# Hybrid attention and pooling block on one core: keys of the first chunk copied earlier on Pool, and the last four row tiles finished one by one

**Profiler page.** How to read it: one execution, slowest core, us unless ns; L and a number is a source line. 1 busy time by engine, 2 the same in 40 slices (tenths; PEclk the granted TensorE clock), 3 DMA queues, 4 the chain that set the end, 5 groups by cost and what they waited for, 6 DMA issues and landing times.

```text
span 1261.3 us, 16835 instructions
## 1 busy us (share of the span) xinstructions
PE 1239.1 (98%) x6085; PEld 999.5 (79%) x6085; DVE 779.0 (62%) x1237; ACT 568.9 (45%) x1346; POOL 177.0 (14%) x178
## 2 busy tenths in 40 slices
PE   9999999899999999999999999999999999999996
PEld 9788888777777777888788888887777777788885
DVE  6553635457575756957776544436666676695757
ACT  6632222255454545433656322224555555434435
POOL 1154645500000001100011211111000000200000
PEclk9999999999999999999999999999999999999998
DMA  9525344401001111833252211111111011252333
GB/s 355 201 84 176 124 153 137 143 34 35 34 34 34 34 34 62 339 100 117 90 193 72 98 50 50 50 50 34 34 48 37 34 34 35 87 208 91 117 100 150
DMA packets 34137, 122.60 MB, mean 97 GB/s; under 512 B 3552, under 2 KB 3584, under 8 KB 34080
## 3 DMA queue, kind: packets, MB, share of 16 engines
q1 hardware_dynamic: 21392, 74.98, 17.5%
q0 software_dynamic: 12688, 46.83, 10.4%
HBM read 100.83 MB, written 20.97 MB: 97 GB/s over the span
## 4 chain that ended last, share of the span: by engine, by line
PE 92%; DVE 3%; ACT 2%; issue 1%; POOL 1%; DMA 1%; ACTq 0%; POOLq 0%; DVEq 0%
PE ps L1098 19%; PE ps L1099 19%; PE ps L1100 19%; PE ps L1339 7%; PE ps L1341 7%; PE ps L1340 7%; PE ps L1257 3%; PE ps L1312 3%; PE ps L1290 2%; PE ps L1313 1%; PE ps L1140 1%; PE ps L1109 1%; PE ps L1164 1%; PE ps L1147 1%; PE ps L1165 1%
## 5 line engine op out<-in xcount | busy, mean ns | idle before, releaser
L1098 PE MATMUL ps<-zh,wsplit 128*128 128x512 f32 x1072 | 422.9, 394 | 0.1
L1099 PE MATMUL ps<-zl,wsplit 128*128 128x512 f32 x1072 | 418.7, 391 | 0.0
L1100 PE MATMUL ps<-zh,wsplit 128*128 128x512 f32 x1072 | 418.3, 390 | 0.0
L762 DVE TENSOR_TENSOR wsplit<-wraw,wsplit 128x1024 fp32r<-128x1024 f32 x124 | 186.6, 1505 | 117.0 <-ACT wsplit L495 116.9
L1098 PEld LDWEIGHTS ps<-zh,wsplit 128*128 128x128 f32 x1072 | 201.6, 188 | 45.1 <-DVE wsplit L762 0.6
L1100 PEld LDWEIGHTS ps<-zh,wsplit 128*128 128x128 f32 x1072 | 201.6, 188 | 42.7
L1099 PEld LDWEIGHTS ps<-zl,wsplit 128*128 128x128 f32 x1072 | 201.7, 188 | 40.8
L495 ACT ACTIVATE wsplit<-wraw 128x1024 fp32r<-128x1024 f32 x124 | 132.4, 1068 | 157.9 <-PE ps L1341 149.0
L1339 PE MATMUL ps<-wsplit,gsh 128*128 128x512 f32 x448 | 174.7, 390 | 2.2 <-DVE gsl L1008 2.2
L1340 PE MATMUL ps<-wsplit,gsh 128*128 128x512 f32 x448 | 174.3, 389 | 0.0
L1341 PE MATMUL ps<-wsplit,gsl 128*128 128x512 f32 x440 | 171.2, 389 | 0.0
(11 more groups left out here) (158 smaller groups left out, 1415.1 us busy)
## 6 DMA issues: line engine op xcount, KB each, us to landing
wraw<-in_wa SPq DMA_DIRECT2D x36, 512.0 KB, 3.5
wraw<-wt SPq DMA_DIRECT2D x32, 512.0 KB, 3.2
wraw<-in_wq SPq DMA_DIRECT2D x24, 512.0 KB, 3.5
tq<-in_wq POOLq DMA_DIRECT2D x8, 1024.0 KB, 6.2
wt<-tq POOLq DMA_DIRECT2D x8, 1024.0 KB, 5.1
wraw<-wc SPq DMA_DIRECT2D x16, 512.0 KB, 3.2
wraw<-in_wb SPq DMA_DIRECT2D x16, 512.0 KB, 3.3
rows<-in_x POOLq DMA_DIRECT2D x16, 512.0 KB, 10.6
```

The source lines that it names most:

```text
L762: ve.tensor_tensor(wl[:, slot, 0:size], wraw[:, slot, 0:size], wh[:, slot, 0:size].bitcast(F32), ALU.subtract).then_inc(w_lo, 1)
L1098: te.matmul(ps[:, PB[bank], :], w_h, rhs_z(zh, tb, k), start=k == 0, stop=False)
L1099: te.matmul(ps[:, PB[bank], :], w_h, rhs_z(zl, tb, k), start=False, stop=False)
L1100: last = te.matmul(ps[:, PB[bank], :], w_l, rhs_z(zh, tb, k), start=False, stop=k == KT - 1)
```

**Timings so far.**

| what | value |
|---|---|
| median of 3 runs | 1264.59 us (1264.45 to 1267.05) |
| the profiled execution's own time | 1263.11 us |
| its span in the trace | 1261.3 us |
| granted TensorE clock, mean | 0.995 |
| TensorE matmuls busy | 1239.1 us, 98% |
| VectorE / ScalarE / Pool busy | 62% / 45% / 14% |
| chain that ended last | TensorE 92%, VectorE 3%, ScalarE 2%, the rest 1% or less each |

**Reference program.**

```python
z = rms_norm(h, norm_gain[layer])
proj = jnp.einsum("bld,de->ble", z, w_in[layer])
q, k, v, g_attn, u_pool, g_pool = jnp.split(proj, SPLIT_POINTS, axis=-1)
q, k = partial_rotary(q, pos), partial_rotary(k, pos)
o_attn = chunked_window_attention(q, k, v, attn_sinks[layer])   # chunks of 64: own and previous, meta keys always
o_pool = multiscale_pool_mixer(u_pool, w_pool[layer], pool_scale[layer])
gated = jnp.concatenate([jax.nn.silu(g_attn) * o_attn, jax.nn.silu(g_pool) * o_pool], axis=-1)
h = h + jnp.einsum("ble,ed->bld", gated, w_out[layer])
return rms_norm(h, final_norm_gain)[:, N_META:]     # x / sqrt(mean(x^2) + eps) * gain
```

**Change tried.** On Pool the copy of a chunk's keys becomes a function. For the first chunk of a half it is called in round `j == 1` of the loop over weight differences; the second chunk's copy stays behind the loop. TensorE gets a wait of its own for all rotations ahead of the first scores. In stage C, ScalarE sums the squares of the first 512 columns of tiles 4 to 7 in product 4, when it copies them; VectorE adds the epsilon to these four sums in product 6, and the last statistics square the other 512 columns alone and take the sums as the bias of the square root. The last four steps of the second half run in another order of row tiles. The last tile is scaled and stored in two halves.

```diff
@@ sync engine, the last stores
             for t in range(TPG):
                 sp.wait_ge(f_out, NTT * (HALVES - 1) + TPG + t + 1)
-                sp.dma_start(out[HALVES - 1, t].rearrange("p (b n) -> p b n", n=TB), rows[1][t]).then_inc(out_last, 16)
-            sp.wait_ge(out_last, 16 * TPG)
+                there = out[HALVES - 1, t].rearrange("p (b n) -> p b n", n=TB)
+                if t + 1 < TPG:
+                    sp.dma_start(there, rows[1][t]).then_inc(out_last, 16)
+                else:
+
+                    sp.dma_start(there[:, 0, :], rows[1][t][:, 0, :]).then_inc(out_last, 16)
+                    sp.wait_ge(f_out, NTT * HALVES + 1)
+                    sp.dma_start(there[:, 1, :], rows[1][t][:, 1, :]).then_inc(out_last, 16)
+            sp.wait_ge(out_last, 16 * (TPG + 1))
@@ Pool
+                def window_keys(pair, slot):
+                    settle(pool)
+                    pool.wait_ge(s_done, NCH * h + 2 * pair + slot + CREDIT)
+                    gp.tensor_copy(kw[:, META + CH * slot:META + CH * slot + CH], qk[:, 2 * pair + slot, 0, :]).then_inc(ks_in, 1)
+
                 for j in range(HT):
                     cols = slice(j % 2 * TB, j % 2 * TB + TB)
+                    if j == 1:
+
+                        pool.wait_ge(rot_done, (1 + HT) * h + 1)
+                        window_keys(0, 0)
...
                 pool.wait_ge(rot_done, (1 + HT) * (h + 1))
                 gp.memset(ubuf[:, 0:PRE - META], 0.0).then_inc(u_halo, 1)

-                with pool.Fori(0, NCH // 2) as pair:
+                window_keys(0, 1)
+                with pool.Fori(1, NCH // 2) as pair:
                     for slot in range(2):
-                        n = NCH * h + 2 * pair + slot
-                        c = 2 * pair + slot
-                        settle(pool)
-                        pool.wait_ge(s_done, n + CREDIT)
-                        gp.tensor_copy(kw[:, META + CH * slot:META + CH * slot + CH], qk[:, c, 0, :]).then_inc(ks_in, 1)
+                        window_keys(pair, slot)
@@ ScalarE, final_stats
+                src, bias = rows[tg][i], epst
                 if tg > 0:
-                    act.wait_ge(r_copy, TPG * (h + 1))
-                square(rows[tg][i], spill, f_ss[:, t % 4:t % 4 + 1]).then_inc(f_ssq, 1)
+                    act.wait_ge(f_bias, h + 1)
+                    src, spill, bias = src[:, 1, :], spill[:, 1, :], f_b1[:, i:i + 1]
+                square(src, spill, f_ss[:, t % 4:t % 4 + 1]).then_inc(f_ssq, 1)
                 act.wait_ge(f_ssq, k + 1)
-                sc.activation(f_sd[:, t % 4:t % 4 + 1], f_ss[:, t % 4:t % 4 + 1], ACT.Sqrt, bias=epst).then_inc(f_std, 1)
+                sc.activation(f_sd[:, t % 4:t % 4 + 1], f_ss[:, t % 4:t % 4 + 1], ACT.Sqrt, bias=bias).then_inc(f_std, 1)
@@ ScalarE, product 4 of stage C
                         sc.activation(rows[1][t][:, 0, :], rows_in[1][:, t, 0, :], ACT.Copy).then_inc(r_copy, 1)
+                        square(rows_in[1][:, t, 0, :], junk[:, 0:TB], f_s1[:, t:t + 1]).then_inc(f_early, 1)
+                        act.wait_ge(f_early, TPG * h + t + 1)
@@ VectorE, final_rows and stage C
-            def final_rows(h, t):
+            def final_rows(h, t, parts=(slice(0, NTB),)):
...
-                ve.scalar_tensor_tensor(row, row, f_rs[:, i:i + 1], gain, ALU.mult, ALU.mult).then_inc(f_out, 1)
+                for part in parts:
+                    ve.scalar_tensor_tensor(row[:, part, :], row[:, part, :], f_rs[:, i:i + 1], gain[:, part, :], ALU.mult, ALU.mult).then_inc(f_out, 1)
...
+                    if p == 6 and k == 4:
+                        dve.wait_ge(f_early, TPG * (h + 1))
+                        dve.wait_ge(r_copy, TPG * (h + 1))
+                        ve.tensor_tensor(f_b1, f_s1, epst.to_broadcast([P, TPG]), ALU.add).then_inc(f_bias, 1)
...
-            final_rows(HALVES - 1, NTT - 1)
+            final_rows(HALVES - 1, NTT - 1, parts=(0, 1))
@@ TensorE
+
+                pe.wait_ge(rot_done, (1 + HT) * (h + 1))
                 scores(NCH * h, 0)
...
-                for s in range(C_STEPS - 2):
+                for s in range(C_STEPS - 4):
                     step(s)
-                for ts in (range(TPG),) if h + 1 < HALVES else ([0, 1], [2], [3]):
-                    step(C_STEPS - 2, ts)
-                    step(C_STEPS - 1, ts)
+
+                S = C_STEPS
+                last_steps = [((S - 4, S - 3), (0, 1)), ((S - 2, S - 1), (0,)), ((S - 2, S - 1), (1,)), (range(S - 4, S), (2,)), (range(S - 4, S), (3,))]
+                for steps, ts in [(range(S - 4, S), range(TPG))] if h + 1 < HALVES else last_steps:
+                    for s in steps:
+                        step(s, ts)
```

More of the change, by code:

```diff
@@ L149, in build @@
         epst = small[:, 12:13]
+        f_s1, f_b1 = stat[:, 4:8], stat[:, 12:16]
         nsinks = stat[:, 64:72]
@@ L197, in build @@
         f_ssq, f_std, f_rstd, f_out = sem("f_ssq"), sem("f_std"), sem("f_rstd"), sem("f_out")
+        f_early, f_bias = sem("f_early"), sem("f_bias")
         zero_r = sem("zero_r")
```

**Estimate beforehand.** TensorE at full clock was taken to bound almost the whole span. From 1264.59 us, 5.1 us for the earlier key copy and 0.7 us for the tail came off, giving 1258.8 us, range 1257.2 to 1261.6.

**Effect.** New time over old: 0.9951, so close to no change.

| what | before | after |
|---|---|---|
| median, 6 runs each | 1264.74 us (1263.93 to 1267.05) | 1258.02 us (1257.32 to 1261.79) |
| ratio, 95% interval | | 0.9951 (0.9936 to 0.9967) |
| the profiled execution's own time | 1263.11 us | 1257.71 us |
| its span | 1261.3 us | 1255.9 us |
| granted TensorE clock, mean | 0.995 | 0.998 |

The kernel is faster; 1258.8 us had been forecast, with a range of 1257.2 to 1261.6. TensorE's busy time fell by only 1.0 us, while the span fell by 5.4: most of what went was idle time.

What follows compares the result with a forecast made beforehand.

Steps and rivals of the forecast that it cites:

- The wait: Before the first half's first scores: TensorE's idle 3.39 us all go once the key copy moves ahead of Pool's weight differences.
- The low clock behind the wait: Behind the first half's wait: clock of 0.85, 0.50, 0.79 costs 1.7 us of matmul time, expected to go.
- The second half: Key copy in the second half: Pool has no differences and TensorE did not wait there, so nothing is gained.
- The tail: End of the kernel, bound by VectorE's chain of adds, statistics and row scalings: 0.7 us gained in sum.
- The last store: End of the tail: the last store is half as large and its first half leaves early, about 0.4 us gained.
- The wait for the first statistics: Tail, before row tile 4: halving the last squares takes about 0.45 us off ScalarE's 1.06 us, exposed once.
- The last tile's wait: Tail, before the last tile: its short wait goes too, about 0.15 us gained.
- The added costs: Tail: the added bias op and the split scaling give back about 0.3 us.
- The new order of matmuls: Tail: needs step 55's low part about 1.3 us early; TensorE stalls, hidden because VectorE is free only near 1248.6.
- The way to a slower kernel: Tail stall drops the clock, tiles 6 and 7 come 4.7 us later, softmax takes back 5.1 us: about 1267 us; slower 0.02.

**Why the prediction was right, and where its small terms were off.**

The main cause: TensorE stood idle 3.39 us in the first half because a copy of keys that takes 0.25 us stood on Pool behind weight differences and their store, 8.0 us of work (7.22 + 0.80) for a later stage. Moving that copy forward removed the wait and the low clock that followed it, 5.04 us in the traces. With the earlier copy alone the kernel took 1258.85 us against 1264.62, and from Pool's last weight differences of the first half to its fourth key copy it took 34.76 us, as with the whole change, against 39.80 before.

Point by point:

- The wait was read as removable in full, since the rotation that TensorE really needs was written by 242.70 and its last projection matmul ended near 244.7. This held: nothing stands in front of the scores in the trace after, and no later wait took its place. The wait is 3.39 of the 5.04 us by TensorE's idle time, and 3.36 when the clock's share below is taken off.
- The low clock behind the wait was priced at 1.7 us, from the granted clock of three stretches (0.85, 0.50, 0.79). This held: with the wait kept in the kernel before but filled with 14 matmuls of no use, the clock stayed at 1.00 and the same stretch was 1.68 us shorter; TensorE's busy time in it is 1.65 us less with the change. The Trainium skill, "TensorE: Matmul & The Clock Gate", section "HAM oscillation — how this bites in real kernels", says that a wait between bursts of matmuls lets the clock be gated down so that the next burst starts at the low rate. The trace agrees that the clock falls after the wait (0.50 is the 1.2 GHz level, 1.00 the 2.4 GHz one), but the burst did not start at the low rate here: the 16 score matmuls took 1.25 us as in the kernel after, and only the matmuls behind them took 0.63 us instead of 0.39. In the kernel whose wait was filled, the transposes behind another wait, of 2.10 us, did start slow (1.97 us instead of 1.09). Kernel before:

```profile
249.28 0.69 PE L1098 MATMUL ps<-zh,wsplit 128*128 128x512 f32 x1
249.77 0.63 PE L1099 MATMUL ps<-zl,wsplit 128*128 128x512 f32 x1
```

- The second half was said to gain nothing, because TensorE did not wait there. The trace shows no gain that belongs to it: the 0.54 us between the first half's fourth key copy and the last one arose at the change of halves, where ScalarE waited for a load.
- The tail was said to gain 0.7 us; it gained 0.60. The sum is close in part by luck, because terms were off in opposite ways. The last store, cut in two, was put at about 0.4 us: from VectorE's last operation to the end of the span it was 3.44 us before (1257.86 to 1261.3) and 3.28 after (1252.62 to 1255.9), so it gained 0.16. That is the term that was mis-sized: half the bytes took little off the time behind the last store (median from issue to landing 3.1 us for stores of 512 KB before, 2.9 us for the two of 256 KB after). The other terms were right or better. The wait for the first statistics fell from 0.95 to 0.52 us (0.43, where 0.45 was said). The last tile's wait, put at 0.15, was worth 0.24: from the start of the last scaling but one to the start of the last it was 1.64 us before (1254.94 to 1256.58) and 1.40 after (1249.80 to 1251.20). The added costs, put at 0.3 us, were 0.14 for the scaling in two parts (1.42 instead of 1.28 us) and 0.08 for the later start of the adds.
- The new order of matmuls was said to make TensorE stall by about 1.3 us without harm. It stalled 1.14 and 0.38 us, and the end did not feel it. With the old order of matmuls put back in the changed kernel the stalls went, and from Pool's last key copy to the end of the span it was 197.47 us instead of 197.41. So the order brings next to nothing: VectorE reaches the adds 185.3 us after that copy with either.
- The way to a slower kernel was that this stall would drop the clock, and that the softmax of the first chunk would take the 5.1 us back. TensorE waited nowhere between 225 and 300 us, so the softmax took nothing back, and the granted clock stayed at 1.00 behind 1.14 us of idle time (second row; busy us per engine, then the clock, third from the right):

```profile
1238.00:1240.00 2.00, 0.86 (x4) 0.42 (x4) 1.96 (x4) 1.97 (x5) 0.56 (x1) 1.00 0.00 0
1240.00:1242.00 2.00, 2.00 (x9) 1.64 (x10) 1.96 (x3) 0.90 (x3) 0.54 (x1) 1.00 0.65 262
```

What is not settled: the medians differ by 6.7 us, the parts found in the traces (5.04 and 0.60) sum to 5.6. The interval of the ratio, 0.9936 to 0.9967, is 4.2 to 8.1 us and holds both. Single executions differ by as much (Pool's last differences began between 239.35 and 242.11 us in six traces), so I give the excess no cause. What halving the squares and cutting the store bring was not tried apart, only read from the trace; the tail's changes without the earlier copy took 0.61 us off the time behind the last key copy, and the kernel took 1264.29 us against 1264.62, no difference by the times.

**What to carry to other kernels.**

A few tenths of a microsecond of work that a busy engine waits for should not queue on a slow engine behind work for a later stage: look for the releaser of the wait, then for what that engine did just before, and issue the small thing as soon as its data exist. Price a wait of TensorE by its length plus the matmul time at a reduced clock behind it; here that was 3.36 + 1.68 us. Where the tail of a kernel is bound by another engine, a new order of TensorE's work may bring nothing: here it made TensorE end 2.1 us later, and the tails of the two kernels differed by 0.06 us.

**What the runs showed of the hardware.**

The clock fell after the wait of 3.39 us (three stretches of 2 us: 0.85, 0.50, 0.79), though only more than 1 us after matmuls had begun again. In the kernel whose wait was filled with matmuls, it fell after one of 2.10 us at the start of the kernel that followed another of 0.57 us and short transposes (0.94, 0.50, 0.71). It did not fall after 1.14 us behind 0.38 us at the end of the kernel after. So a load that lands late at the start of the kernel can cost TensorE more than the delay itself.

VectorE and Pool slowed each other in two places. The rotation's sum on VectorE, which reads two operands from SBUF, took 2.30 us beside Pool's weight differences, and 1.21 us in the second half without them. The small key copy took 0.25 us in the first half and 1.23 us in the second. VectorE and Pool around it, kernel after:

```profile
695.61 3.42 DVE L782 TENSOR_TENSOR wsplit<-wraw,wsplit 128x1024 fp32r<-128x1024 f32 x1
```

```profile
694.59 3.36 POOL L406 TENSOR_TENSOR rotsrc<-rotsrc,cos_t 128x1024 f32<-128x1024 f32 x1 [3.85 <-DVE swapped L864]
697.89 1.23 POOL L432 COPY kw<-qk 128x64 f32<-128x64 f32 x1
```

VectorE's subtraction, 1.23 us elsewhere, ended near 699.03, about 1.1 us after Pool's multiplication did; the copy issued just then ended near 699.12. Read that way, each waited for the other to finish whole. The Trainium skill, "SBUF — State Buffer", section "SBUF: two separate sides", says that the two engines take a shared pair of ports by an exclusive lock, held for a whole instruction; these rows agree with it. It cost nothing here, because TensorE needs these keys only in the attention stage, more than 150 us later.
